# GLA q|k and key/value 1+2 as single jobs of 4 KB rows, memory keys as one job, small projections beside a gate, and a new order of pieces and steps

**Profiler page.** The page is one execution under the profiler, slowest core; times in us unless marked ns, Lnnn a source line. Parts: engine busy times, 40 slices in busy tenths (PEclk is TensorE's granted clock), DMA queues, the critical chain, the costliest instruction groups (busy, mean ns, idle before and its releaser), DMA issues.

```text
span 308.8 us, 4421 instructions; the slowest of 8 cores (285.2 to 308.8 us)
## 1 busy us (share of the span) xinstructions
PE 258.3 (84%) x1832; PEld 143.5 (46%) x1832; DVE 60.5 (20%) x142; ACT 59.9 (19%) x145; POOL 21.6 (7%) x34
## 2 busy tenths in 40 slices
PE   1185988999999699999899999999999945655764
PEld 0051333767633243476678967766766611111121
DVE  2411004510401600232662252000002200100010
ACT  2623005320130320162421113003014100000000
POOL 2040000950000000000500000000000000000000
PEclk9999899988888688888886688888899977565565
DMA  5999996999999999992420439999889999999981
GB/s 139 245 318 304 310 319 159 277 329 324 318 304 315 315 294 297 323 316 109 151 98 3 136 88 283 322 313 340 280 306 304 323 341 322 304 314 333 336 303 47
DMA packets 33015, 81.56 MB, mean 264 GB/s; under 512 B 6011, under 2 KB 10962, under 8 KB 32995
## 3 DMA queue, kind: packets, MB, share of 16 engines
q1 hardware_dynamic: 32995, 81.27, 83.7%
HBM read 81.13 MB, written 0.13 MB: 263 GB/s over the span
## 4 chain that ended last, share of the span: by engine, by line
PE 59%; DMA 24%; SPq 9%; DVE 4%; ACT 2%; issue 1%; DVEq 0%; ACTq 0%
PE ps L615 16%; PE ps L608 13%; DMA raw<-in_w_branch 13%; PE ps L595 9%; DMA raw<-in_w_out 6%; SPq L497 5%; DMA raw<-in_w_in 5%; PE ps L556 4%; PE ps L896 3%; PE ps L622 2%; PE ps L815 2%; PE ps L692 1%; PE ps L796 1%; PE ps L628 1%; SPq L499 1%
## 5 line engine op out<-in xcount | busy, mean ns | idle before, releaser
L608 PE MATMUL ps<-raw,xt 128*128 128x512 f32 x96 | 53.6, 710 | 5.8 <-DMA raw<-in_w_in 3.5
L615 PE MATMUL ps<-xt,raw 128*128 128x256 f32 x192 | 51.9, 431 | 0.0
L595 PE MATMUL ps<-raw,xo 128*32 128x256 f32 x512 | 40.5, 428 | 11.9 <-DMA raw<-in_w_in 11.8
L615 PEld LDWEIGHTS ps<-xt,raw 128*128 128x128 f32 x192 | 40.3, 215 | 11.7 <-issue 4.9
L608 PEld LDWEIGHTS ps<-raw,xt 128*128 128x128 f32 x96 | 20.2, 222 | 33.3 <-issue 30.4
L595 PEld LDWEIGHTS ps<-raw,xo 128*32 128x32 f32 x512 | 14.2, 116 | 34.5 <-issue 23.2
L595 PE MATMUL ps<-raw,share_b 128*32 128x256 f32 x128 | 13.7, 491 | 8.0 <-DMA raw<-in_w_mem_kv 7.9
L1512 POOL TENSOR_TENSOR share_b<-share_c,vect 64x480 f32<-64x480 f32 x8 | 11.4, 1421 | 35.4 <-ACT share_c L991 34.8
L595 PE MATMUL ps<-raw,yt_b 128*32 128x256 f32 x64 | 7.8, 573 | 5.4 <-DMA raw<-in_w_branch 5.4
L1194 DVE TENSOR_REDUCE ssk<-squares 128x4 f32<-128x256 f32 x7 | 2.9, 414 | 47.6 <-ACT vs L975 27.0
L595 PEld LDWEIGHTS ps<-raw,share_b 128*32 128x32 f32 x128 | 4.2, 123 | 15.9 <-DMA raw<-in_w_mem_kv 11.1
(11 more groups left out here) (232 smaller groups left out, 258.7 us busy)
## 6 DMA issues: line engine op xcount, KB each, us to landing
raw<-in_w_in SPq DMA_DIRECT2D x92, 512.0 KB, 11.8
raw<-in_w_branch SPq DMA_DIRECT2D x24, 512.0 KB, 16.8
raw<-in_w_mem_kv SPq DMA_DIRECT2D x16, 512.0 KB, 15.7
raw<-in_w_out SPq DMA_DIRECT2D x8, 512.0 KB, 18.3
raw<-in_w_cmp_k SPq DMA_DIRECT2D x4, 512.0 KB, 15.9
raw<-in_w_cmp_v SPq DMA_DIRECT2D x4, 512.0 KB, 11.2
xtok<-in_x SPq DMA_DIRECT2D x2, 512.0 KB, 6.8
memx<-in_mem SPq DMA_DIRECT2D x1, 1024.0 KB, 18.3
```

The source lines that it names most:

```text
L595: ins = pe.matmul(own_bank(job)[j * TO:(j + 1) * TO, 0:OC], st, w[:, j * OC:(j + 1) * OC], start=first, stop=last, skip_group_check=True)
L608: ins = pe.matmul(tall_bank(t), xt[:, 2 * s + d, t * P:(t + 1) * P], w[:, d, :], start=first and d == 0, stop=last and d == 1)
L615: ins = pe.matmul(o, w[:, d, m * P:(m + 1) * P], xt[:, 2 * s + d, :], start=first and d == 0 and m % 2 == 0, stop=last and d == 1, skip_gr ...
```

**Starting point.**

| | before |
|---|---|
| time, median of 3 runs | 314.97 us (314.23 to 315.28) |
| profiled execution: span of the slowest core (its own time outside the profile is not recorded) | 308.8 us |
| spans, cores 0 to 3 | 285.2, 292.1, 289.6, 290.9 us |
| spans, cores 4 to 7 | 308.7, 306.6, 304.5, 308.8 us |
| mean granted TensorE clock, median of die 0 / die 1 | 0.886 / 0.799 |
| TensorE busy (matmul) | 258.3 us, 84% |
| VectorE / ScalarE / GpSimd busy | 60.5 / 59.9 / 21.6 us |
| moved by DMA | 81.56 MB, mean 264 GB/s |
| packets: all / under 512 B / under 2 KB | 33015 / 6011 / 10962 |
| chain that ended last, by engine | PE 59%, DMA 24%, SP's queue 9%, DVE 4% |

**Reference program.**

```python
xn = rms_norm(x, norm_gain)
proj = xn @ w_in                      # (256, 1024) @ (1024, D_IN)
(gla_q, gla_k, gla_v, gla_lr, gla_gate, nsa_q, nsa_kv, nsa_g, nsa_gate, mem_q, mem_gate, merge) = split(proj)

log_a = log_sigmoid(gla_lr @ w_gla_alpha + b_gla_alpha) / 16          # rank 16, 4 heads of 128
o = gla_chunked(q * 128**-0.5, k, v, log_a)                           # linear attention with decay
y_a = rms_norm(o, gla_out_norm) * silu(gla_gate)

q = rope(rms_norm(nsa_q, nsa_q_norm), positions)                      # 16 heads of 64
kv = nsa_kv.reshape(B, S, 6, 4, 64)                                   # 3 key/value pairs, 4 heads
k_c, k_s, k_w = (rope(rms_norm(kv[:, :, 2 * i], nsa_k_norm[i]), positions) for i in range(3))
kc, vc = nsa_compress(k_c, ...), nsa_compress(kv[:, :, 1], ...)       # windows of 32, gelu, 2 matmuls each
o = g0 * compressed_attention + g1 * selected_attention + g2 * window_attention   # g = sigmoid(nsa_g)
y_b = o * silu(nsa_gate)

mkv = rms_norm(mem, mem_norm_gain) @ w_mem_kv                         # 256 memory tokens, 4 heads of 256
y_m = memory_attention(rms_norm(mem_q), rms_norm(mk), mv) * silu(mem_gate)

z = einsum('bscw,cwd->bscd', stack([y_a, y_b, y_m]), w_branch)
return x + sum(sigmoid(merge) * z) @ w_out
```

**Modification.** GLA queries and keys, which lie side by side in the weight matrix, become one job `gqk` of eight pieces with 4 KB rows; key/value 1 and 2 become `kv12`, and the two halves of the memory keys `mk`, of the same form. These jobs now occupy up to four PSUM banks at once (0, 1, 6, 7), so the rotation of the other steps avoids bank 6 while one runs. The piece `small` is gone: the rank columns are loaded as 16 more columns of the pieces of `gg`, the branch gates as 48 more columns of `ng`, and a slot grows from 1024 to 1072 columns. Keys 1 and 2 of a token tile are rotated, normalised and transposed together; the scores of attention s.0 to s.3 take two heads of one branch each instead of two branches of one head. A slot is now chosen as the one that comes free first. The stream, the places of the small loads and the orders of all engines are new.

```diff
-TALL = ("kv0", "kv1", "kv2", "gk", "mk0", "mk1")
-JOBS = WIDE + TALL + ("gq", "cmp0", "cmp1", "small")
-PIECES = {j: 8 if j in WIDE else 4 for j in JOBS}
-PIECES["small"] = 1
+TALL = ("kv0", "kv12", "gqk", "mk")
+JOBS = WIDE + TALL + ("cmp0", "cmp1")
+PIECES = {j: 4 if j in ("kv0", "cmp0", "cmp1") else 8 for j in JOBS}
+TALL_BANKS = {"kv0": (0, 1), "gqk": (0, 1, 7), "kv12": (0, 1, 6, 7), "mk": (0, 1, 6, 7)}
+BESIDE = {"gg": RANK, "ng": NH * 3}
 RAW_SLOTS = 17
+SLOT = 1072
...
 STREAM = """
-    gg*8 kv0*1 ng*2 kv0*1 ng*2 kv0*1 ng*2 kv0*1 ng*2 small*1 gk*1 gq*1 nq*1 gk*1 gq*1 nq*1 gk*1 gq*1 nq*1 gk*1 gq*1
-    nq*1 kv1*1 nq*1 kv1*1 nq*1 kv1*1 nq*1 kv1*1 nq*1 kv2*1 mga*2 kv2*1 mga*2 kv2*1 mga*2 kv2*1 mga*2 cmp0*4 cmp1*4
-    mq*8 mk0*1 mg*2 mk0*1 mg*2 mk0*1 mg*2 mk0*1 mg*2 mk1*1 mgb*2 mk1*1 mgb*2 mk1*1 mgb*2 mk1*1 mgb*2 gv*8 mgm*8 za*8
-    zb*8 mv*8 zm*8 out*8
+    kv0*4 ng*5 gqk*6 ng*2 gqk*1 ng*1 cmp1*1 gqk*1 cmp1*3 nq*3 kv12*1 nq*1 kv12*1 nq*2 kv12*3 nq*2 kv12*1 cmp0*3 kv12*1
+    cmp0*1 kv12*1 mg*8 mga*8 gg*8 mq*8 mgm*8 mgb*8 gv*2 mk*1 gv*1 mk*1 gv*2 mk*1 gv*1 mk*1 gv*2 mk*1 zb*1 mk*1 zb*2 mk*1
+    zb*1 mk*1 zb*4 za*8 mv*8 zm*8 out*8
 """
-LOADS = {"x0": 0, "x1": 0, "rope": 0, "mask": 8, "alpha": 12, "sums": 16, "w2": 20, "mem": 40}
+LOADS = {"x0": 0, "x1": 0, "rope": 4, "mask": 12, "alpha": 65, "sums": 10, "w2": 31, "mem": 51}
...
 ORDER = { "pe": """
-        *3 xt_turn.3 xt_turn.0 xt_turn.2 xt_turn.1 *17 vc_turn.0 vc_turn.1 *1 k_turn.0.0 alpha.0 k_turn.0.1 ng_turn
-        *1 alpha.1 *11 gq_turn *9 k_turn.1.0 k_turn.1.1 *1 q_turn *9 mt_turn.3 *1 mt_turn.0 mt_turn.2 *2 decay.0
-        k_turn.2.0 k_turn.2.1 decay.1 s.0 decay.2 mt_turn.1 *1 decay.3 s.1 p_turn.0 *2 cmp_turn.0 pv.0 s.2 own_att.0
-        p_turn.1 *1 own_att.1 s.3 pv.1 att kc p_turn.2 cs pv.2 *2 p_turn.3 mixed.a.0 cmp_turn.1 pv.3 cs_turn
-        mixed.a.1 vc *2 o_cmp *7 mq_turn yb_turn *12 mk_sum.0 *13 mk_sum.1 *2 ms *4 mp_turn *2 mixed.m.0 ya_turn *1
-        mixed.m.1 *29 ym_turn *8 acc_turn *8 out_turn
+        xt_turn.0 xt_turn.1 xt_turn.2 xt_turn.3 *7 vc_turn.0 vc_turn.1 *3 k_turn.kv0.0 k_turn.kv0.1 *12 ng_turn gq_turn
+        *4 cmp_turn.1 *2 vc *10 q_turn *20 k_turn.kv12.0 cmp_turn.0 *1 k_turn.kv12.1 *1 kc *1 s.0 s.1 cs *1 p_turn.0 s.2
+        pv.0 p_turn.1 s.3 pv.1 p_turn.2 cs_turn *1 pv.2 p_turn.3 *1 pv.3 o_cmp *3 yb_turn *1 mt_turn.0 mt_turn.1 alpha.0
+        alpha.1 mt_turn.2 *2 mt_turn.3 *3 decay.0 decay.1 decay.2 decay.3 *7 mq_turn own_att.0 *1 own_att.1 *3 att *2
+        mixed.a.0 mixed.a.1 *19 ya_turn *12 mk_sum.0 *3 mk_sum.1 *1 ms *3 mp_turn mixed.m.0 mixed.m.1 *8 ym_turn *8
+        acc_turn *8 out_turn
 """, ...
+def slot_plan():
+    frees, slot, after, arrivals, value = [-1] * RAW_SLOTS, {}, {}, [0] * RAW_SLOTS, {}
+    for tick, (job, s) in enumerate(TICKS):
+        a = min(range(RAW_SLOTS), key=frees.__getitem__)
+        after[tick] = frees[a]
+        frees[a] = tick
+        slot[tick] = a
+        arrivals[a] += 16
+        value[tick] = arrivals[a]
+    return slot, after, value
...
             def weights(tick):
-                dst, arrived = raw_piece(tick), raw_sem(tick)
-                if tick >= RAW_SLOTS:
-                    sp.wait_ge(piece_done.sem, piece_done.of(tick - RAW_SLOTS))
-                if job == "small":
...
-                    return
+                dst, arrived = raw_piece(tick)[:, 0:2 * NCOL], raw_in[slot_of[tick]]
+                if slot_after[tick] >= 0:
+                    sp.wait_ge(piece_done.sem, piece_done.of(slot_after[tick]))
...
                 if PIECES[job] == 8:
-                    sp.dma_start(dst, src[:, s, c0:c0 + 2 * NCOL]).then_inc(arrived, 16)
+                    width = 2 * NCOL + BESIDE.get(job, 0)
+                    sp.dma_start(raw_piece(tick)[:, 0:width], src[:, s, c0:c0 + width]).then_inc(arrived, 16)
...
             def piece(tick):
+                    if job == "gg":
+                        ins = pe.matmul(bank[0:RANK, OC:OC + SEQ], w[:, 0:RANK], xt[:, s, :], start=False, stop=last,
+                                        skip_group_check=True)
+                    if job == "ng":
+                        g = w[:, 0:NH * 3].rearrange("p (g h b) -> p g h b", g=NKV, h=GROUP)
+                        for h in range(GROUP):
+                            o = bank[h * TO:(h + 1) * TO, OC:OC + NKV * 3].rearrange("p (g b) -> p g b", g=NKV)
+                            ins = pe.matmul(o, xo[:, s, :], g[:, :, h, :], start=False, stop=last,
+                                            skip_group_check=True)
+                elif job == "gqk":
+                    for j in range(4):
+                        pe.matmul(ps[j * TO:(j + 1) * TO, OUT_BANK, 0:DK], xo[:, s, :], w[:, j * DK:(j + 1) * DK],
+                                  start=first, stop=last, skip_group_check=True)
+                    for m in range(4):
+                        o = tall_bank(m // 2)[:, (m % 2) * SEQ:(m % 2 + 1) * SEQ]
+                        ins = pe.matmul(o, w[:, NCOL + m * P:NCOL + (m + 1) * P], xt[:, s, :],
+                                        start=first and m % 2 == 0, stop=last, skip_group_check=True)
+                elif job == "kv12":
+                    for t in range(NT):
+                        for b in range(2):
+                            ins = pe.matmul(tall_bank(6 * t + b), xt[:, s, t * P:(t + 1) * P],
+                                            w[:, b * NCOL:(b + 1) * NCOL], start=first, stop=last)
+                elif job == "mk":
+                    for m in range(8):
+                        o = tall_bank(TALL_BANKS["mk"][m // 2])[:, (m % 2) * SEQ:(m % 2 + 1) * SEQ]
+                        ins = pe.matmul(o, w[:, m * P:(m + 1) * P], xt[:, s, :], start=first and m % 2 == 0, stop=last,
+                                        skip_group_check=True)
```

More of the change, by code:

```diff
@@ L108 @@
 """,
     "dve": """
[L110 to L114, removed]
@@ L162, in next @@
         return self.value
-TALL_ORDER = sorted((j for j in JOBS if j in TALL or j == "small"), key=BEGIN.get)
-OWN_ORDER = sorted((j for j in JOBS if j not in TALL_ORDER), key=BEGIN.get)
+TALL_ORDER = sorted(TALL, key=BEGIN.get)
+OWN_ORDER = sorted((j for j in JOBS if j not in TALL), key=BEGIN.get)
 RING_BANKS = (4, 5, 6)
@@ L173 @@
               "mq_turn", "mk_sum", "ms", "mp_turn", "ym_turn", "mixed", "acc_turn", "out_turn")
-ROPED = sorted([("kv", b, t) for b in range(3) for t in range(NT)] + [("q", 0, 0)],
+ROPED = sorted([(kv, t) for kv in ("kv0", "kv12") for t in range(NT)] + [("q",)],
                key=lambda i: PLAN["dve"].index(("rope", i)))
[L178 to L183, removed]
-    return bank, before
+HALVES = {("kv0", 0): (0,), ("kv0", 1): (1,), ("kv12", 0): (0, 1), ("kv12", 1): (0, 1), ("q",): (0,)}
@@ new lines, in roped_before, with halves_before, bank_plan, take @@
+def roped_before(item, same):
+    earlier = [i for i in ROPED[:ROPED.index(item)] if same(i, item)]
+    return earlier[-1] if earlier else None
+def halves_before(item, half):
+    return roped_before(item, lambda a, b: half in HALVES[a])
+def bank_plan():
+    uses = {b: [] for b in (0, 1, 4, 5, 6, 7)}
+    bank, before, busy, last = {}, {}, set(), {b: n for n, b in enumerate(RING_BANKS)}
+    def take(use, banks):
+        before[use] = {b: uses[b][-1] if uses[b] else None for b in banks}
+        for b in banks:
+            uses[b].append(use)
+    steps = [("vec_turn", ()), ("xo_sum", ())] + PLAN["pe"]
+    for n, (name, key) in enumerate(steps):
+        if name == "piece":
+            job, s = TICKS[key[0]]
+            if job in TALL and s == 0:
+                take(("tall", job), TALL_BANKS[job])
+                busy = set(TALL_BANKS[job])
+            if job in TALL and s == PIECES[job] - 1:
+                busy = set()
+        elif name == "pv" and ("pv", ()) not in before:
+            take(("pv", ()), (OUT_BANK,))
+        elif name in RING_STEPS or n < 2:
+            b = min((b for b in RING_BANKS if b not in busy), key=last.get)
+            last[b] = n + len(RING_BANKS)
+            bank[(name, key)] = b
+            take((name, key), (b,))
+    return bank, before
@@ L400, in ring, with bank_reader, tall_readers @@
             return ps[:, ring_bank[(name, key)], :]
[L402 to L415, removed]
+        def bank_reader(name, key, bank):
+            if name == "xt_turn":
+                return [(xt_made(*key), key)]
+            if name == "mt_turn":
+                return [(mt_made(*key), key)]
+            if name == "k_turn":
+                return [(kc_low_done if key[0] == "kv0" else k_turned_done, key[1:])]
+            if name == "pv":
+                return [(o_out_done, ())]
+            if name == "tall":
+                return tall_readers(key, bank)
+            return [(ring_readers[name], key)]
+        def tall_readers(job, bank):
+            if job in ("kv0", "kv12"):
+                return [(rope_done, (job, bank if job == "kv0" else bank // 6))]
+            if job == "gqk":
```

(92 more changed lines are left out.)

305 lines of the change are left out of this document (130 added, 175 removed).

**Forecast.** Weight transfers were taken to set the pace, except where slots are not handed back. 29 + 3 + 2.5 - 10 = 24.5 us off 315 gave about 291 us, 281 to 304 us in 8 cases of 10.

**Outcome.** Faster: a run takes 10.9% less time than it did.

| | before | after |
|---|---|---|
| time, median of 4 runs each | 314.6 us (311.78 to 315.28) | 279.4 us (277.78 to 287.48) |
| ratio | | 0.8907, 95% interval 0.8833 to 0.8982 |
| profiled execution: time / span of the slowest core | not recorded / 308.8 us | 278.74 / 276.6 us |
| spans, cores 0 to 3 | 285.2 to 292.1 us | 269.1 to 274.7 us |
| spans, cores 4 to 7 | 304.5 to 308.8 us | 273.0 to 276.6 us |

The kernel before had cores at a granted clock of about 0.80 in its profiled execution and in 13 of 14 executions timed later, and the one with all cores at 0.86 to 0.89 took 297.0 us, so about half of the 35 us is time that the old order loses only at the low clock.

What follows compares the result with a forecast made beforehand.

Steps and rivals of the forecast that it cites:

- The gap at 140 to 180 us: Steps that free no slot stall weight transfers; about 29 us lost, most expected back with light pieces between the steps.
- The heavy front: Key/value 0, q|k, key/value 1+2, compression first: slots fill by about 120 us on the throttled die, 10 us new idle.
- 4 KB rows: Seven jobs of 2 KB rows, 14 MB, go over to 4 KB rows: 45 into 42.5 us, 2.5 us saved.
- Loads and early start: Later position lookup, missing small loads and an earlier first heavy piece: worth some 3 us.
- The other side: Heavy front and late memory keys make TensorE the bound twice, two 15 us holes: about 317 us; slower 0.07.

Runs made afterwards that it cites:

- the kernel with light pieces between the steps: Kernel before, own jobs and loads; 32 light pieces gathered, 1 to 2 between attention, decay and compression steps, memory keys late: 300.4 us.

**Why the prediction of 291 us (281 to 304) missed.**

The change gave 279.4 us, 35 us under the kernel before, where 24.5 us had been forecast. The main cause of the measured outcome is the new order of pieces and steps, which takes 30 us of idle time from the DMA engines: these stood still for 49.4 us of the 308.8 us before and for 19.1 of 276.6 us after. It was shown from both sides. The new order put on the old jobs, with their 2 KB rows and the small piece, took 281.6 us; the old order put on the new jobs took 305.2 us, with a gap of 33 us at the old place. Putting the attention, compression and decay steps of the changed kernel into one block, with only the order of VectorE's memory query steps altered to fit, took 327.5 us. About half of the 35 us depends on the clock: with all cores at 0.86 to 0.89 the kernel before took 297.0 us in the one execution of that kind.

- **The gap at 140 to 180 us: right.** The forecast counted 29 us of lost transfer time there and said that light pieces between the steps give it back. The rates there are now 324, 296, 244 and 309 GB/s instead of 84, 122, 37 and 107, and the idle time there fell from 29.6 to 2.0 us.
- **The heavy front: wrong, and this is the step that failed.** The forecast said that a key/value piece "takes eight matmuls of 710 ns, 5.7 us", so that the slots fill by about 120 us, and charged 10 us of new idle time. None of it came. At a granted clock of 0.81 each of the eight matmuls of such a piece did last about 700 ns, but the next one started some 550 ns after it: they overlap, and their sum is not the time of a piece. The chain of waits has it. Before, at 0.81 (start, duration, work, one piece each; one piece at 104.6 us, at a clock of 0.63, did take 5.8 us):

```profile
86.94 4.42 PE ps L608 x8
91.36 0.67 PE ps L595 x8
92.02 4.42 PE ps L608 x8
```

  After, core 6, at full clock, where x24 are three pieces, 3.5 us each, and the last of the 44 front pieces starts at 98.31 us. The light pieces behind it (L648) wait for their weights:

```profile
74.64 10.57 PE L677 MATMUL ps<-raw,xt 128*128 128x512 f32 x24
...
98.31 3.70 PE L677 MATMUL ps<-raw,xt 128*128 128x512 f32 x8
101.94 3.23 PE L648 MATMUL ps<-raw,xo 128*32 128x256 f32 x56
108.21 1.08 PE L648 MATMUL ps<-raw,xo 128*32 128x256 f32 x8 [3.04 <-DMA raw<-in_w_in]
```

  TensorE was through the front at 101.9 us, took seven pieces that had already arrived, and then waited six times for a transfer, 5.8 us in all up to 118 us: it was not so far behind the weights that the slots ran out. Nor was it at the low clock. With only the small loads put back, a core at 0.81 was through the front at 111.5 us and waited for a transfer at 118.0 us, and its DMA share was 1.00 to 1.01 from 20 to 140 us; with the new order on the old jobs it was 0.98 to 1.01 from 60 to 120 us at the same clock. Without the charge the forecast's own sum is 29 + 3 + 2.5 = 34.5 us, thus 280.5 us. That this comes so near the 279.4 us is partly luck, by the next three points.
- **4 KB rows, 2.5 us: too much.** Fetched again in 2 KB rows the changed kernel took 281.3 us (278.0 to 285.0) against 279.4 (277.8 to 287.5), with 0.8 us more transfer time; in the executions with every core at 0.86 or more the two kernels took the same, 278.0 to 280.1 and 277.8 to 280.1 us. The 312 and 330 GB/s compared in the forecast were of stretches that differ in more than row length. It also counted seven jobs and 14 MB; six jobs change, 24 pieces or 12.6 MB, as key/value 0 keeps its 2 KB rows. The Trainium skill, "DMA: Bandwidth & Descriptors", section Specifications, puts the smallest transfer for full rate at 512 B; by it both row lengths run alike, and this run agrees within its spread.
- **Loads and early start, 3 us: not resolved.** With the small loads put back alone the kernel took 281.6 us (278.5 to 285.6). The earlier first heavy piece was not tried by itself.
- **What the sum left out: the clock.** The 29 us were read from a core whose die had a granted clock of 0.80. Core 3 of the same execution, with 0.894, had shares of 0.48 and 0.74 at 140 to 160 and 160 to 180 us, that is 10.4 + 5.2 = 15.6 us of gap, and ended at 290.9 us; after the change it ended at 272.2. TensorE sets the length of the gap, so the old order loses more where the clock is low: over all executions on record its cores under 0.85 had a median span of 308.3 us and the others 290.3. With the new order on the old jobs these medians are 276.6 and 272.0 us. The new order loses something there too: with the small loads put back, a core at 0.81 stood still for 12.0 us at 140 to 180 us. The Trainium skill, "TensorE: Matmul & The Clock Gate", section "Seeing it yourself" in Part 1, names a peak-current limiter that takes a whole die to 13/16 of the clock, 81.2%. The rows of 0.81 agree with the figure, but not with the whole die: in one execution of the changed kernel cores 4 and 5 had mean clocks of 0.83 and 0.82 while cores 6 and 7 of the same die had 0.92.
- **The other side** did not come: the forecast had feared that the heavy front and the late memory keys make two gaps of some 15 us that give all back, about 317 us. From 180 to 240 us, with the late memory keys, the DMA share is 0.99 and 1.00.

**What to carry to other kernels.**

When weights stream through a ring of slots, look for stretches where the DMA share falls while the compute engine is busy, and move pieces of the stream between the steps that free no slot. Do not count the cover as slots times the time of one: 17 slots of 1.65 us were taken for 28 us, and with all steps in one block of 69 us the transfers went on for only 18 us into it; nearly all of the other 51 us, 48, was added to the time. Take the length of a piece from the chain of waits or from starts, not from the mean duration times the count, which counts overlap twice. Read the gap on cores at different clocks before pricing it, since a gap that TensorE sets changes with its clock: here 29.6 us at 0.81 and 15.6 us at 0.894.

**What the runs showed of the hardware.**

- With the steps in one block the granted clock was 0.50 (1.2 GHz) in three stretches of 10 us in a row, 150 to 180 us, while TensorE was busy for 8.65, 6.95 and 8.35 of each 10 us. Before that it had waited for weights again and again, 13.5 of 20 us busy at 120 to 140 us, and then ran the small matmuls of the steps, 8.4 of 10 us busy at 140 to 150 us; the clock fell at 146 to 148 us. The block took 69 us for it and for its waits. With the new order on the old jobs a core was at 0.50 from 136 to 154 us too, and there TensorE was busy for 10.0 of 10 us at 140 to 150.
- Halving the rows of 24 pieces, 3456 packets more, changed neither the transfer time (258.3 against 257.5 us) nor the time beyond its spread.
- Matmuls of 128x512 in float32 at a granted clock of 0.81 lasted 698 to 813 ns each, and eight of them together 4.4 us; at full clock they lasted 592 to 697 ns, and eight took 3.5 to 3.6 us.
- Where only some cores of an execution had the low clock, they were pairs (0 and 1, 2 and 3, and so on), not always whole dies: in one execution of the kernel with light pieces between the steps cores 0 and 1 had 0.94 and 0.93 and all others 0.83 to 0.85.
- At a granted clock of 0.80 on one die the same execution of the kernel before differed by 17 us between the dies (medians 290.2 and 307.6 us); in the kernel after, both at 0.911, by 4 us (271.3 and 275.5 us).
